# One transformer block on eight cores: another division of PSUM in attention, and the last stage's beginning reordered

**Profile.** How to read it: one execution, slowest core, us unless ns; L and a number is a source line. 1 busy time by engine, 2 the same in 40 slices (tenths; PEclk the granted TensorE clock), 3 DMA queues, 4 the chain that set the end, 5 groups by cost and what they waited for, 6 DMA issues and landing times. The chain is left out here.

```text
span 2649.9 us, 49272 instructions; the slowest of 8 cores (2616.9 to 2649.9 us)
## 1 busy us (share of the span) xinstructions
PE 2070.2 (78%) x17408; PEld 1085.0 (41%) x17408; DVE 1143.2 (43%) x1730; ACT 1427.6 (54%) x1805; POOL 629.5 (24%) x412
## 2 busy tenths in 40 slices
PE   0233354559999999899999999797299999999997
PEld 0111122225555554455555544375044444444443
DVE  4635756453233333333333322285344445444532
ACT  1021111128888888788888888676233334333431
POOL 0035996000000000000000000285123333333322
PEclk9666666769999999999999999899599999999998
DMA  6096332234444446644344443342536645664543
GB/s 123 1 157 102 95 107 76 80 46 89 73 84 70 79 73 105 113 87 103 78 95 83 103 87 79 89 139 64 160 112 152 148 130 116 155 146 132 117 96 72
DMA packets 312172, 266.01 MB, mean 100 GB/s; under 512 B 207952, under 2 KB 239440, under 8 KB 307152
## 3 DMA queue, kind: packets, MB, share of 16 engines
q1 hardware_dynamic: 226144, 201.51, 28.7%
q0 software_dynamic: 64528, 59.15, 16.0%
q10 hardware_dynamic: 21264, 2.20, 0.6%
HBM read 229.17 MB, written 95.40 MB: 122 GB/s over the span
## 5 line engine op out<-in xcount | busy, mean ns | idle before, releaser
L873 ACT ACTIVATE PTp<-psa 128x1024 bf16<-128x1024 f32 x1024 | 970.6, 1039 | 151.4 <-PE psa L818 146.4
L818 PE MATMUL psa<-QT,KT 96*128 96x512 bf16 x2048 | 615.0, 381 | 3.2 <-DVE QT L907 3.2
L830 PEld LDWEIGHTS psa<-VA,PTp 128*128 128x128 bf16 x8192 | 362.2, 97 | 376.1 <-issue 242.3
L830 PE MATMUL psa<-VA,PTp 128*128 128x65 bf16 x8192 | 415.9, 193 | 53.8 <-DVE OB L929 37.2
L1463 PE MATMUL psa<-c_hT,wg 128*128 128x512 bf16 x1536 | 365.4, 381 | 5.5 <-DMA wg<-wsc 5.5
L1294 ACT ACTIVATE gth<-psa,bgh 128x512 f32<-128x512 f32 x192 | 132.0, 687 | 301.2 <-PE psa L1463 301.2
L918 DVE CAST zo<-psa 128x512 bf16<-128x512 f32 x128 | 88.5, 691 | 429.3 <-PE psa L796 429.3
L796 PE MATMUL psa<-zh,wzz 128*128 128x512 bf16 x1024 | 264.6, 381 | 4.9 <-issue 3.1
L1463 PEld LDWEIGHTS psa<-c_hT,wg 128*128 128x128 bf16 x1536 | 149.7, 98 | 186.2 <-issue 12.2
L586 PE MATMUL psa<-ident_b,hb 128*128 128x128 bf16 x256 | 29.6, 287 | 240.0 <-DVE hT L534 172.4
L1478 PE MATMUL psa<-zT,wbr 128*128 128x512 bf16 x768 | 196.7, 380 | 1.5 <-DVE ot L1353 1.5
(11 more groups left out here) (221 smaller groups left out, 2459.2 us busy)
## 6 DMA issues: line engine op xcount, KB each, us to landing
wg<-wsc SPq DMA_DIRECT2D x192, 256.0 KB, 2.7
wzz<-wsc SPq DMA_DIRECT2D x64, 512.0 KB, 5.7
xt<-x SPq DMA_DIRECT2D x32, 512.0 KB, 5.0
zsc<-zo SPq DMA_DIRECT2D x64, 256.0 KB, 2.8
out<-x POOLq DMA_DIRECT2D x32, 512.0 KB, 4.7
out<-ot POOLq DMA_DIRECT2D x32, 512.0 KB, 6.5
zT<-zsc SPq DMA_DIRECT2D x24, 512.0 KB, 7.3
wsc<-w_in POOLq DMA_DIRECT2D x40, 256.0 KB, 6.1
```

Source lines behind the costliest of these rows:

```text
L818: o = pe.matmul(PS[2 * (n % 3) + i][:, :], lhsT=T["KT"][h % 2][0:96, kt * 128:(kt + 1) * 128], rhs=T["QT"][qi % 2][0:96, :], start=True, s ...
L830: o = pe.matmul(PS[6][:, q * 65:(q + 1) * 65], lhsT=T["PTp"][n % 3][:, i * 512 + q * 128:i * 512 + (q + 1) * 128], rhs=T["VA"][h % 2][:, k ...
L873: act.activation(out=T["PTp"][n % 3][:], in_=T["PSP"][n % 3][:, :], func=AF.Exp, scale=scale).then_inc(S["m_p"], 1)
```

**Old kernel.**

| What | Value |
|---|---|
| Time before, median of 3 (lowest, highest) | 2644.09 us (2639.0, 2885.88) |
| The profiled execution's own time | 2651.4 us |
| Its span, slowest core (cores: 2616.9 to 2649.9) | 2649.9 us |
| TensorE matmul busy | 2070.2 us (78%) |
| ScalarE busy | 1427.6 us (54%) |
| VectorE busy | 1143.2 us (43%) |
| GpSimd busy | 629.5 us (24%) |
| Exponentials of attention (L873): busy, idle before them | 970.6, 151.4 us |
| Score matmuls (L818): busy | 615.0 us |
| Value matmuls (L830): busy | 415.9 us |
| z projections (L796): busy | 264.6 us |
| TensorE busy from 700 to 1000 us, granted clock | 283.20 of 300 us, 1.00 |
| TensorE busy from 1850 to 1900 us, granted clock | 3.57 of 50 us, 0.53 |

**Computes.**

```python
h = rms_norm(x, pre_norm); proj = h @ w_in            # 1024 -> 6048
u_ssm, z_ssm, c_q, c_kv, k_rope, z_mla, q_mem, z_mem, gate_logits = split_columns(proj)
y_ssm = s5_branch(u_ssm, ...)                         # state space, both directions; gelu; y * sigmoid(y @ glu_w + glu_b)
q, kv = rms_norm(c_q) @ w_q_up, rms_norm(c_kv) @ w_kv_up   # 8 heads: 64 + 32 rotary; 64 keys, 64 values
s = einsum(qn, k_nope) + einsum(qr, k_rope)           # every query with every key
p = softmax(s * 96 ** -0.5); y_mla = p @ v            # 8 x 4096 x 4096
y_mem = softmax(q_mem @ k_mem * 128 ** -0.5) @ v_mem  # 4 heads, 256 memory rows
gates = sigmoid(gate_logits + b_gate)                 # 3 x 1024 per token
merged = sum_b gates_b * ((silu(z_b) * y_b) @ w_branch_b)
out = x + rms_norm(merged @ w_out, post_norm)
```

**Change tried.** Attention: the scores get two pairs of banks instead of three, the output two banks that alternate by item, and the side products two banks that alternate by their turn. TensorE now waits for exponential n before it issues scores n + 2 and values n. The z projections go as two matmuls in each of eight iterations instead of four in each of four; the query, key, value and transpose steps move to other iterations. VectorE copies in the new order.

Last stage: the biases gb and bg and the constant mhalf are loaded and halved in setup, and the post-norm vector is waited for only by the first output. The first hT, wgl and half of the first y are loaded from ScalarE's queue. For the first chunk, memory attention comes ahead of the GLU, with the activations of z spread between the heads; the factor 0.5 on wbr moves into the product that gates y.

```diff
-Q_AT, TR_AT, KV_AT, Z_AT = 3, 11, (6, 13), (0, 8)
+Q_AT, TR_AT, KV_AT, Z_AT = 5, 13, (12, 14), (0, 7)
...
@@ -765,45 +771,53 @@
 
 def m_pe(pe, T, S):
     PS, turn = T["PS"], m_uses()
-    side = PS[7]
+
+    def side(*key):
+
+        return PS[6 + turn[key] % 2]
...
+        if turn["q", qi] > 2:
+            pe.wait_ge(S["m_free"], turn["q", qi] - 2)
...
-    def z_half(qi, i, half):
+    def z_part(qi, i, part):
 
         c = qi // NQ
-        if half == 0:
-            pe.wait_ge(S["m_free"], turn["z", qi, i] - 1)
+        if part == 0:
+            if turn["z", qi, i] > 2:
+                pe.wait_ge(S["m_free"], turn["z", qi, i] - 2)
             pe.wait_ge(S["ld_wzz%d" % (qi % 2)], 16 * (qi // 2 + 1))
             pe.wait_ge(S["ld_zh%d" % (c % 2)], 16 * (c // 2 + 1))
-        for k in range(4 * half, 4 * half + 4):
-            o = pe.matmul(side[:, :], lhsT=T["wzz"][qi % 2][:, i, k, :], rhs=T["zh"][c % 2][:, k, :], start=(k == 0), stop=(k == 7))
-        if half == 1:
+        for k in range(2 * part, 2 * part + 2):
+            o = pe.matmul(side("z", qi, i)[:, :], lhsT=T["wzz"][qi % 2][:, i, k, :], rhs=T["zh"][c % 2][:, k, :], start=(k == 0), stop=(k == 7))
+        if part == 3:
             o.then_inc(S["m_side"], 1)
...
@@ -815,19 +829,18 @@
                 pe.wait_ge(S["m_free"], turn["kv", h, 11])
         for i in range(2):
             kt = 2 * p + i
-            o = pe.matmul(PS[2 * (n % 3) + i][:, :], lhsT=T["KT"][h % 2][0:96, kt * 128:(kt + 1) * 128], rhs=T["QT"][qi % 2][0:96, :], start=True, stop=True)
+            o = pe.matmul(PS[2 * (n % 2) + i][:, :], lhsT=T["KT"][h % 2][0:96, kt * 128:(kt + 1) * 128], rhs=T["QT"][qi % 2][0:96, :], start=True, stop=True)
         o.then_inc(S["m_sc"], 1)
 
     def values(n):
         qi, p = divmod(n, NPAIR)
         h = qi // NQ
-        pe.wait_ge(S["m_p"], n + 1)
-        if p == 0 and qi > 0:
-            pe.wait_ge(S["m_o"], qi)
+        if p == 0 and qi > 1:
+            pe.wait_ge(S["m_o"], qi - 1)
         for i in range(2):
             kt = 2 * p + i
             for q in range(4):
-                o = pe.matmul(PS[6][:, q * 65:(q + 1) * 65], lhsT=T["PTp"][n % 3][:, i * 512 + q * 128:i * 512 + (q + 1) * 128], rhs=T["VA"][h % 2][:, kt, 0:65], start=(kt == 0 and q == 0), stop=(kt == NT - 1), skip_group_check=True)
+                o = pe.matmul(PS[4 + qi % 2][:, q * 65:(q + 1) * 65], lhsT=T["PTp"][n % 3][:, i * 512 + q * 128:i * 512 + (q + 1) * 128], rhs=T["VA"][h % 2][:, kt, 0:65], start=(kt == 0 and q == 0), stop=(kt == NT - 1), skip_group_check=True)
         o.then_inc(S["m_pv"], 1)
 
     for b in range(4):
@@ -849,12 +862,15 @@
     for n in range(NITEM * NPAIR):
         qi, p = divmod(n, NPAIR)
         h, qg = divmod(qi, NQ)
+        pe.wait_ge(S["m_p"], n + 1)
         if n + LA < NITEM * NPAIR:
             scores(n + LA)
+        if p == 0:
+            z_part(qi, 0, 0)
         values(n)
         for i in range(2):
-            if p in (Z_AT[i], Z_AT[i] + 1):
-                z_half(qi, i, p - Z_AT[i])
+            if p > 0 and p - Z_AT[i] in range(4):
+                z_part(qi, i, p - Z_AT[i])
         if ("q", qi + 1) in turn and p == Q_AT:
             q_proj(qi + 1)
         if p in KV_AT and ("kv", h + 1, 2 * qg + KV_AT.index(p)) in turn:
@@ -870,12 +886,16 @@
         act.wait_ge(S["m_sc"], n + 1)
         if n >= 3:
             act.wait_ge(S["m_pv"], n - 2)
-        act.activation(out=T["PTp"][n % 3][:], in_=T["PSP"][n % 3][:, :], func=AF.Exp, scale=scale).then_inc(S["m_p"], 1)
+        act.activation(out=T["PTp"][n % 3][:], in_=T["PSP"][n % 2][:, :], func=AF.Exp, scale=scale).then_inc(S["m_p"], 1)
 
 
 def m_dve(dve, T, S):
     PS, rope, krT, turn = T["PS"], T["rope"], T["krT"], m_uses()
-    side = PS[7]
+
+    def side(*key):
+
+        return PS[6 + turn[key] % 2]
+
     tq1, tq2, rinv = T["tq1"], T["tq2"], T["rinv"]
     r = slice(64, 96)
     for i in range(2):
...
-        pv = PS[6][:, 0:260].rearrange("p (q c) -> p q c", c=65)
+        pv = PS[4 + qi % 2][:, 0:260].rearrange("p (q c) -> p q c", c=65)
...
-    sp.dma_start(out=T["wgl"][:], in_=H["glsc"].rearrange("(k p) c -> p k c", p=128)).then_inc(S["ld_gl"], 16)
     load_q(0)
     load_z(0, 1)
-    load_y(0)
+    for j2 in range(2):
+        for g in range(4):
+            sp.dma_start(out=T["yT"][0][g * 16:(g + 1) * 16, :, j2 * 256:(j2 + 1) * 256], in_=v[g, 15 - j2]).then_inc(S["ld_y0"], 16)
     load_z(0, 2)
     load_z(0, 0)
-    load_hT(0)
     load_wg(0)
-    sp.dma_start(out=T["gb"][:], in_=col_view(H["glu_b"]), allow_slow_non_contiguous=True).then_inc(S["ld_cc"], 16)
-    sp.dma_start(out=T["bg"][:], in_=H["b_gate"].rearrange("o (k p) -> p (o k)", p=128), allow_slow_non_contiguous=True).then_inc(S["ld_cc"], 16)
     load_wg(1)
     load_wg(2)
     for b in range(3):
         sp.dma_start(out=T["wbr"][:, b], in_=H["wbsc"][b].rearrange("(k p) c -> p k c", p=128)).then_inc(S["ld_wb"], 16)
-    sp.dma_start(out=T["gpost"][:], in_=H["post_norm"].partition_broadcast(128)).then_inc(S["ld_cc"], 16)
+    sp.dma_start(out=T["gpost"][:], in_=H["post_norm"].partition_broadcast(128)).then_inc(S["ld_gp"], 16)
...
-    pool.memset(T["mhalf"][:], -0.5).then_inc(S["c_setup"], 1)
-    pool.wait_ge(S["ld_wb"], 48)
-    pool.tensor_scalar(out=T["wbr"][:, 0], in0=T["wbr"][:, 0], scalar1=0.5, scalar2=None, op0=ALU.mult).then_inc(S["c_half"], 1)
...
-    act.wait_ge(S["c_setup"], 3)
-    for i in range(12):
+    act.dma_start(out=T["chT"][0][:], in_=H["hsc"][0]).then_inc(S["ld_hT0"], 16)
+    act.dma_start(out=T["wgl"][:], in_=H["glsc"].rearrange("(k p) c -> p k c", p=128)).then_inc(S["ld_gl"], 16)
+    v = H["ysc"].rearrange("(m g) J p c -> g J p m c", g=8)
+    for j2 in range(2):
+        for g in range(4, 8):
+            act.dma_start(out=T["yT"][0][g * 16:(g + 1) * 16, :, j2 * 256:(j2 + 1) * 256], in_=v[g, 15 - j2]).then_inc(S["ld_y0"], 16)
+    for i in range(4):
         tanh_z(0, i)
-    for m in range(4):
-        tanh_gl(0, m)
     for c in range(NQ):
         for h in range(4):
             exp(c, h)
             if c > 0:
                 square(4 * c - 4 + h)
+            else:
+                tanh_z(0, 4 + 2 * h)
+                tanh_z(0, 5 + 2 * h)
+        if c == 0:
+            for m in range(4):
+                tanh_gl(0, m)
...
         dve.wait_ge(S["c_yg"], n + 1)
         dve.wait_ge(S["c_zs"], 12 * c + 8 + m + 1)
-        dve.tensor_tensor(out=z, in0=z, in1=T["yg"][n % 2][:], op=ALU.mult).then_inc(S["c_zm0"], 1)
+        dve.scalar_tensor_tensor(out=z, in0=z, scalar=0.5, in1=T["yg"][n % 2][:], op0=ALU.mult, op1=ALU.mult).then_inc(S["c_zm0"], 1)
 
     def mem_norm(c, h):
         n = 4 * c + h
@@ -1348,26 +1366,28 @@
     def out_scale(ti):
         i = ti % 4
         dve.wait_ge(S["c_rs"], ti + 1)
+        if ti == 0:
+            dve.wait_ge(S["ld_gp"], 16)
         if ti >= 3:
             dve.wait_ge(S["st_out%d" % (ti % 3)], 16 * (ti // 3))
         dve.scalar_tensor_tensor(out=T["ot"][ti % 3][:], in0=T["PSP"][1 + i % 2][:, :], scalar=T["sso"][:, 6 + i % 2:7 + i % 2], in1=T["gpost"][:], op0=ALU.mult, op1=ALU.mult).then_inc(S["c_ot"], 1)
 
-    dve.wait_ge(S["ld_cc"], 48)
-    dve.wait_ge(S["c_setup"], 1)
-    dve.tensor_scalar(out=T["gbh"][:], in0=T["gb"][:], scalar1=0.5, scalar2=None, op0=ALU.mult).then_inc(S["c_setup"], 1)
-    dve.tensor_scalar(out=T["bgh"][:], in0=T["bg"][:], scalar1=0.5, scalar2=None, op0=ALU.mult).then_inc(S["c_setup"], 1)
-    for i in range(12):
+    for i in range(4):
         silu(0, i)
-    for m in range(4):
-        gated_y(0, m)
     for c in range(NQ):
         for h in range(4):
             mem_norm(c, h)
-            if c > 0 and h < 3:
+            if c == 0:
+                silu(0, 4 + 2 * h)
+                silu(0, 5 + 2 * h)
+            elif h < 3:
                 out_scale(4 * c - 4 + h)
             mem_gated(c, h)
             if c > 0 and h == 3:
                 out_scale(4 * c - 1)
+        if c == 0:
+            for m in range(4):
+                gated_y(0, m)
...
 
-    for m in range(4):
-        glu(0, m)
     for c in range(NQ):
         for h in range(4):
             if h == 0:
@@ -1495,12 +1515,14 @@
                 scores(c, h + 1)
         if c == 0:
             pe.wait_ge(S["ld_hT0"], 16)
-            pe.wait_ge(S["ld_wb"], 48)
-            pe.wait_ge(S["c_half"], 1)
         else:
             pe.wait_ge(S["ld_hT%d" % (c % 2)], 16 * (c // 2 + 1))
         gate(c, 0)
         turn_rows(c, 3)
+        if c == 0:
+            for m in range(4):
+                glu(0, m)
+            pe.wait_ge(S["ld_wb"], 48)
```

More of the change, by code:

```diff
@@ L323, in setup_dve @@
     c.on(dve.tensor_copy(out=T["pat"][:], in_=T["patf"][:]))
+    dve.wait_ge(S["ld_cc"], 32)
+    c.on(dve.tensor_scalar(out=T["gbh"][:], in0=T["gb"][:], scalar1=0.5, scalar2=None, op0=ALU.mult))
+    c.on(dve.tensor_scalar(out=T["bgh"][:], in0=T["bg"][:], scalar1=0.5, scalar2=None, op0=ALU.mult))
+    c.on(dve.memset(T["mhalf"][:], -0.5))
     return c
```

(66 more changed lines are left out.)

19 lines of the change are left out of this document (7 added, 12 removed).

**Predicted.** Attention was taken as bound by nearly level ScalarE exponentials and TensorE, the last stage's start by the post-norm vector's load. 2644 - 70 (attention) - 35 (last stage) = 2539 us; predicted 2540 us, range 2500 to 2590.

**After the run.** Change in run time: -3.4%.

The change takes 2551 us where the kernel before takes 2640: the ratio is 0.9662, with a 95% interval from 0.964 to 0.9684, so 89 us are saved. Numbers here are from executions in which neither die (half of the cores) ran at a lowered clock.

A forecast was written before the change was run, and what follows sets the result against it.

The forecast's parts named there:

- The long iterations: Attention after the change: eight iterations with two extra projection matmuls, and the query iteration, take 0.67 + 0.44 = 1.11 us each.
- The strongest rival: Attention: ring and two-matmul iterations add, 1.2 us in half the iterations, 18.4 us an item, 2670 us; slower given 0.02.
- The ring of two score pairs: Attention: exponential 1.02, hand-over 0.11, weights 0.03, scores to exponential 0.75; 1.91 us for two iterations, 0.955 each.
- One row: Attention before the change: a profile row ending with 0.43 us of idle was said to show TensorE waiting elsewhere.
- The sum in attention: Walking an item's iterations gives about 16.4 us against 17.5 before; 1.1 x 64 = 70 us saved.
- near 0.9: Attention after the change: average us of each of the seven iterations in an item that are not 1.11 us long.
- The second output bank: Attention, boundary between items: the wait for the single output bank goes with the change; no separate size given.
- The last stage: Stage after attention: earlier gate product, less a few us returned by gated outputs and loads in flight; 35 us saved.
- the wait for the post-norm vector: Last stage before: begins near 1848 us but waits until 1885.75 for this last load; the change takes it off the start.
- The first gate product: Last stage: at 1924.35 before, near 1885 after; queries land ten us in, then some 25 us of activations and heads.
- The loads: Last stage: loads still in flight, with the gated outputs that now follow the gate, return a few us of the gain.

**Why the prediction was right, and where it was not.**

The forecast was 2540 us; the kernel takes 2551, a saving of 89 us against about 104 forecast (70 in attention, 35 in the last stage). The direction, the two places and the order of size were right. Part of the closeness is luck: in the profiled executions, in the mean of the eight cores, 47 us were saved in attention, 6 in its opening, which the forecast didn't have, and 41 in the last stage.

**Main cause.** Attention works in 64 items of 16 iterations. In each iteration TensorE makes the scores for one exponential of ScalarE, and in some it also does a piece of the z projections. Those pieces held TensorE long enough to starve ScalarE. Four extra matmuls in an iteration made it 1.55 us long against 0.92 us of exponential; two make it 1.11. The idle time before the 1024 exponentials fell from 151.4 to 53.9 us, attention from 1122 to 1068 us on the slowest core and from 1115 to 1068 in the mean of the eight. With the attention part alone the kernel took 2588 to 2597 us against 2643 to 2648 (and 2671 once), 56 us of the 89.

That the pieces' size is the lever is shown best with the new banks in place. With them and the old four-matmul pieces the kernel took 2663 us, slower than before, and the exponentials around a long iteration stood 1.54 us apart. With two matmuls in a piece it took 2588 to 2597 us. Four iterations of 1.54 and four of 0.955 against eight of 1.11 make 1.10 us an item; measured are 17.84 - 16.79 = 1.05. The other steps' places differ between these two as well. On the old banks the pieces alone do not pay: with badly placed neighbours nothing was saved (ratio 1.0027), and with better ones 29 us, but in that kernel TensorE's wait at the item's boundary had gone too, 33 us of it. Long pieces in the better places were not run, so on the old banks the two are not separated.

**The long iterations** were forecast at 1.11 us each, nine an item. The trace after shows nine of 1.10 to 1.13 in the mean. Right. The strongest rival, that the wait for an exponential adds to the projection matmuls and makes these iterations 1.2 us, did not come.

**The ring of two score pairs** (exponential, hand-over to TensorE, scores, hand-back) was forecast at 1.91 us for two iterations. The trace after shows 1.91 (959.14 to 961.05). Right. Its price is real: with the new banks but the old four-matmul pieces an item took 17.84 us against 17.53, and TensorE waited 64.1 us for exponentials.

**One row was read wrongly**, without harm to the sum: 0.43 us of idle was taken as TensorE waiting. It is an idle of the weight load before the value matmuls (962.46), which waited for the exponential that ended at 962.35. TensorE's score matmuls of the kernel before ran on until 962.53:

```profile
961.93 0.60 PE L818 MATMUL psa<-QT,KT 96*128 96x512 bf16 x2
```

**The sum in attention was oversized.** Adding up the sixteen iterations of an item gave 16.4 us and 70 us in all; measured are 16.69 and 54 on the slowest core, 47 in the mean of the eight. Two terms were off. The item before was taken from the slowest core, 17.5 us, where the mean of the eight is 17.42 and the median item of that core 17.3, so some of the saving was not there to be won. And the seven iterations without a projection or query piece were put "near 0.9", where they average 0.95: they fall back to the ring's 0.955, and the key, value and transpose steps, which the sum left out, stand in three of them (1.10, 1.06 and 0.97 us in the mean). An item without such steps, from 950.77 to 967.32 us, is 16.55 us long. The mean is 0.14 us above that: the first item took 19.2 us, one other 17.8, and about half of the others 0.1 to 0.3 us more. Why single items pause in either kernel stays open.

**The second output bank was credited wrongly.** The forecast let the wait for the output bank at the item's boundary, 37.2 us in all or 0.6 an item, go because of the second output bank. With that bank taken back from the changed attention an item took 16.82 us instead of 16.79. What removes the wait is the projection piece now put ahead of the item's first values: it gives TensorE work while VectorE divides. Moving that piece, and keeping steps out of the last iteration, cut the boundary's wait from 56.8 to 4.1 us on the old banks; the step in the last iteration accounts for 19 us of this, and the rest is the piece.

**The second side bank was not in the forecast at all.** With it taken back from the changed attention, the kernel took 2678 to 2681 us, some 87 us more than the changed attention and 36 more than before. The second projection group waited 66.1 us for the query's three copies, and in the item looked at ScalarE idled 1.29 us behind a wait of 1.04. The opening of attention, where the first keys and values are made, went back from 15 to 24 us. With three score pairs, one side bank and the group one iteration later the same kind of wait was 27.4 us and an item took 16.91. So with these places the change can't do without the second side bank; whether it could with the group one iteration later was not run.

**The last stage** was forecast at 35 us and gave 33 by the times (41 in the profiled executions). The reason given, the wait for the post-norm vector, was most of it, but one term was missed: the 8.23 us in the chain of waits right behind that wait, on a halving of 4 values per partition. It was VectorE kept waiting by GpSimd's halving of the branch weights; without that operation the same instruction took 0.17 us and the kernel 8.5 us less. The freed vector itself brought 18 us more. The remaining 7 us, by subtraction, are the new order of the work and the second queue, which were not run alone. The first gate product came 29.6 us into the stage, some 8 us sooner than forecast, and 47.5 us sooner than before; at the end of the stage 41 of these remain. The first branch product came at 43.5 us, 39 sooner than before: the GLU, 5.52 us of TensorE, and the gated outputs now stand between the two, as forecast. The loads gave back little: TensorE waited 1.57 us for the fourth gate product's weights, issued behind 17.27 us of small loads, and 8.4 us for gate weights in the whole stage, where it was 5.5 before.

**What to carry to other kernels.**

Size the filler work between two bound steps by the slack of one iteration, and then look at what each piece waits for on both sides: the place of a step, and whose copy-out stands ahead of the critical one, can be worth as much as a bank. When a pipeline gives up lookahead to win banks, look at every other wait of the issuing engine again: with two score pairs and one side bank a wait of 1.04 us of TensorE was followed by 1.29 us in which ScalarE idled. When two changes are made at once, run each alone before the saving is put down to one of them. Compare the mean of the cores and not only the slowest one: here the slowest core's pauses made 54 us out of 47. In a start-up, find the load that is issued last and ask who waits for its semaphore without needing its data.

**What the runs showed of the hardware.**

A 128x4 operation of VectorE on SBUF took 8.23 us while a 10.59 us operation of GpSimd ran, and ended at 1894.14, within 0.02 us of GpSimd's end (1883.53 + 10.59 = 1894.12); with GpSimd idle it took 0.17 us. The Trainium skill, SBUF — State Buffer, in "Who interferes with whom", names one pair of ports that these two engines share and calls it an exclusive lock. By that rule, the trace agrees: VectorE's instruction waited for the whole of the other's, and didn't merely slow down.

One exponential of 1024 columns takes 1.02 us from start to end, but in an unbroken run of seven of the kernel before, 6.52 us long, they followed each other every (6.52 - 1.02) / 6 = 0.92 us, an overlap of 0.10. In the kernel after:

```profile
956.03 14.16 ACT L889 ACTIVATE PTp<-psa 128x1024 bf16<-128x1024 f32 x14 [0.37 <-PE psa L843]
```

Fourteen in a row took 14.16 us, (14.16 - 1.02) / 13 = 1.01 us each on average, since scores that come 1.11 us apart leave nothing to overlap. Busy time rose from 970.6 to 1014.3 us for the same work, so a busy ScalarE there is partly one that lost its overlap. The Trainium skill, ScalarE: Activation LUTs, in "What ACT_TABLE_LOAD costs", gives the overlap of back-to-back activations as about 93 ns, which agrees with the 0.10 us of the kernel before.
